# Inner products moved behind half a gate projection, a Tanh table fetched before a wait, and PSUM banks re-dealt around an HGRN2 mixer

**Profiler page.** The page is one execution under the profiler, slowest core; times in us unless marked ns, Lnnn a source line. Parts: engine busy times, 40 slices in busy tenths (PEclk is TensorE's granted clock), DMA queues, the critical chain, the costliest instruction groups (busy, mean ns, idle before and its releaser), DMA issues.

```text
span 3717.2 us, 53190 instructions; the slowest of 8 cores (3709.9 to 3717.2 us)
## 1 busy us (share of the span) xinstructions
PE 3639.4 (98%) x18680; PEld 1739.2 (47%) x18680; DVE 1848.5 (50%) x3218; ACT 1244.9 (33%) x2207; POOL 251.8 (7%) x384
## 2 busy tenths in 40 slices
PE   7999999999999999999999999999999999999998
PEld 2444444444456544444444444444445554444443
DVE  4647623132677775232266575222257777623225
ACT  3325421111577543101143253111147755410103
POOL 0000000000033200000000000000003330000000
PEclk9999999999999999999999999999999999999999
DMA  6455124341112012211245111112111111112212
GB/s 149 71 111 137 35 47 101 57 102 35 35 24 47 24 35 65 61 34 35 43 117 132 38 44 37 35 35 46 35 35 24 31 39 35 35 35 39 41 34 91
DMA packets 74047, 204.94 MB, mean 55 GB/s; under 512 B 4288, under 2 KB 39232, under 8 KB 57664
## 3 DMA queue, kind: packets, MB, share of 16 engines
q0 software_dynamic: 34496, 142.62, 21.0%
q1 hardware_dynamic: 39296, 58.92, 4.8%
HBM read 292.75 MB, written 34.60 MB: 88 GB/s over the span
## 4 chain that ended last, share of the span: by engine, by line
PE 83%; DVE 7%; ACT 6%; issue 2%; DMA 1%; DVEq 0%; ACTq 0%; SPq 0%; POOLq 0%
PE ps L542 33%; PE ps L516 26%; PE ps L477 8%; PE ps L563 6%; PE ps L587 4%; PE ps L464 2%; DVE work L1074 2%; PE ps L491 1%; ACT work L864 1%; DVE hT_sb L942 1%; ACT L864 1%; ACT work L760 1%; DVE work L1089 1%; DVE work L1115 1%; ACT work L840 1%
## 5 line engine op out<-in xcount | busy, mean ns | idle before, releaser
L542 PE MATMUL ps<-hT_sb,slot 128*128 128x512 bf16 x5632 | 1219.2, 379 | 0.0
L516 PE MATMUL ps<-aT_sb,slot 128*128 128x512 bf16 x4864 | 1063.5, 379 | 6.3 <-DVE xT_sb L1009 4.3
L542 PEld LDWEIGHTS ps<-hT_sb,slot 128*128 128x128 bf16 x5632 | 551.1, 98 | 664.5
L516 PEld LDWEIGHTS ps<-aT_sb,slot 128*128 128x128 bf16 x4864 | 475.2, 98 | 578.6 <-issue 10.7
L1018 DVE TENSOR_TENSOR aT_sb<-ps,work 128x512 bf16<-128x512 f32 x352 | 243.0, 691 | 935.8 <-PE ps L542 934.4
L819 ACT ACTIVATE work<-ps 128x512 f32<-128x512 f32 x352 | 210.0, 597 | 1394.1 <-PE ps L542 1385.0
L1009 DVE TENSOR_TENSOR xT_sb<-ps,xT_sb 128x512 f32<-128x512 f32 x640 | 428.0, 687 | 418.5 <-PE ps L516 418.3
L587 PE MATMUL ps<-hT_sb,slot 128*128 128x512 bf16 x1536 | 351.4, 382 | 11.7 <-ACT work L850 8.5
L477 PE MATMUL ps<-hT_sb,slot 128*128 128x512 bf16 x1536 | 344.6, 383 | 7.3 <-DVE hT_sb L942 6.3
L760 ACT ACTIVATE work<-xT_sb 128x512 bf16<-128x512 f32 x432 | 246.4, 620 | 249.0 <-DVE xT_sb L1009 185.0
L942 DVE SCALAR_TENSOR_TENSOR hT_sb<-xT_sb,cst_sb,work 128x512 bf16<-128x512 f32 x368 | 250.0, 745 | 127.4 <-ACT work L771 127.4
(11 more groups left out here) (95 smaller groups left out, 2231.0 us busy)
## 6 DMA issues: line engine op xcount, KB each, us to landing
slot<-wp POOLq DMA_DIRECT2D x108, 1024.0 KB, 8.5
xT_sb<-xT SPq DMA_DIRECT2D x32, 512.0 KB, 9.6
slot<-hat POOLq DMA_DIRECT2D x16, 1024.0 KB, 5.2
outT<-xT_sb SPq DMA_DIRECT2D x32, 512.0 KB, 3.0
slot<-wp POOLq DMA_DIRECT2D x16, 768.0 KB, 8.9
hat<-work SPq DMA_DIRECT2D x32, 256.0 KB, 12.2
hat<-work SPq DMA_DIRECT2D x16, 512.0 KB, 9.1
work<-xT SPq DMA_DIRECT2D x2, 2048.0 KB, 12.3
```

The lines of the kernel that those rows point to most:

```text
L516: mm = e.matmul(ps, lhsT=slot[:, kc, mo * 128:(mo + 1) * 128], rhs=aT[:, kc, tsl(tt)], start=(kc == 0), stop=(kc == nkc - 1))
L542: mm = e.matmul(ps, lhsT=slot[:, kc, co:co + 128], rhs=hT[:, kc, tsl(tt)], start=(kc == 0), stop=(kc == 7))
```

**Timings so far.**

- time, median of 3 runs: 3718.84 us
- the profiled execution's own time: 3718.8 us
- its span on the slowest core: 3717.2 us
- spans of the 8 cores: 3709.9 to 3717.2 us
- PE busy: 3639.4 us (98%)
- DVE, ACT, POOL busy: 1848.5, 1244.9, 251.8 us
- PE's granted clock, mean: 0.995 to 0.996

**Task.**

```python
def hgrn2_mixer(h, w_in, w_out, g_norm, lb):
    q, f, i, og = jnp.split(h @ w_in, 4, axis=-1)
    q = jax.nn.silu(q)
    g = lbf + (1.0 - lbf) * jax.nn.sigmoid(f)      # forget gate
    k = 1.0 - g
    logg = jnp.log(g)
    ...
    o = rmsnorm(o, g_norm)                          # per head, o from the chunked scan below
    o = o * jax.nn.silu(og)
    return o @ w_out

def _gla_chunk_step(state, inp):
    q, k, v, logg = inp
    b = jnp.cumsum(logg, axis=2)
    o_inter = jnp.einsum('bhtk,bhkv->bhtv', q * jnp.exp(b), state)
    attn = jnp.einsum('bhtk,bhsk,bhtsk->bhts', q, k, jnp.exp(dec))
    o_intra = jnp.einsum('bhts,bhsv->bhtv', attn, v)
    new_state = jnp.exp(b_last)[..., None] * state + jnp.einsum('bhsk,bhsv->bhkv', k * jnp.exp(b_last - b), v)
    return new_state, o_inter + o_intra
```

**Patch.** Six edits. In the loop of units, `attend(j - 1, 0)` goes behind `project(j, 2, 0)`; in the tail, `attend(n, 1)` goes behind an output tile. ScalarE applies Tanh to a single column into a scratch tile before it waits for `d_k`, and the small Exp of the decays (`dco`) comes after the large one. GpSimd's decayed states wait for `d_q` too. At the mixer's entrance the last feed-forward output tile and one row of norm sums have banks of their own. At its exit the ring of banks starts at 0 and is widened to 8 banks two token tiles earlier.

```diff
@@ sb(...)
+    tiny = sb("tiny", [128, 2], F32)
@@ out_tile
+            fixed = l == 0 and name == "ffn2" and tt == NT - 1
             for mo in range(4):
                 key = (s, l, name, p, tt, mo)
-                ps = take(("out",) + key, ("o_x", key))
+                ps = take(("out",) + key, ("o_x", key), 4 * p + mo if fixed else None)
@@ hgrn on TensorE, for j in range(NU)
                     turn_k(j - 1)
-                    attend(j - 1, 0)
                 project(j, 2, 0)
                 if j >= 1:
+                    attend(j - 1, 0)
                     attend(j - 1, 1)
                     outer(j - 1, 0)
                 project(j, 2, 1)
@@ the tail
             ring["banks"] = [0, 1, 2, 3]
+            ring["n"] = 0
...
             attend(n, 0)
+            out_tile(sl[1], s, 1, "hgrn", 1, 8, 0)
             attend(n, 1)
-            out_tile(sl[1], s, 1, "hgrn", 1, 8, 0)
...
             square_sums(n)
+            ring["banks"] = list(range(8))
             pe.wait_ge("d_f", (s, 14))
...
             norm_sums((s, "xa1", 2))
-            ring["banks"] = list(range(8))
@@ the step list on TensorE
-                norm_sums((s,) + info)
+                norm_sums((s,) + info, 7 if info == ("mix1", NT - 2) else None)
@@ exps on ScalarE
                 e.activation(out=h_E, in_=h_L, func=AF.Exp, scale=-1.0).then_inc(*inc("a_en", (s, n)))
-                e.activation(out=dco[:, 8 * (n % 2):8 * (n % 2) + 8], in_=dl[:], func=AF.Exp).then_inc(*inc("a_d", (s, n)))
                 act.wait_ge("a_en", (s, n))
                 e.activation(out=h_L, in_=h_L, func=AF.Exp).then_inc(*inc("a_eb", (s, n)))
+                e.activation(out=dco[:, 8 * (n % 2):8 * (n % 2) + 8], in_=dl[:], func=AF.Exp).then_inc(*inc("a_d", (s, n)))
@@ gates on ScalarE
                 act.wait_ge("h_f", (s, j))
+                e.activation(out=tiny[:, 0:1], in_=cc("gn", 0), func=AF.Tanh)
                 if j >= 1:
                     act.wait_ge("d_k", (s, j - 1))
@@ decayed on GpSimd
                         pool.wait_ge("a_d", (s, n))
+                        pool.wait_ge("d_q", (s, n))
```

**Predicted.** The prediction took a loop of waits through Tanh, every 17.80 us, not TensorE alone, to bound the mixer's units. It summed 3718.8 + 11 (loops) - 8 (ends) to about 3722 us, range 3708 to 3737 us.

**Outcome.** Run time stayed within half a per cent, up by 0.20%.

The changed kernel is slower by 0.2%: the ratio to the kernel before is 1.0020, with a 95% interval of 1.0011 to 1.0029, which is no change by the 2% bound. By times that is 3725.75 us against 3718.5 us. The profiled execution took 3728.07 us, its spans are 3719.1 to 3726.5 us, and the granted clock is 0.995 to 0.997.

The account below looks back on a forecast made before the run.

Parts of the forecast that it names:

- the move of the first head's inner products: Between the gate projection's halves, on the loop through Tanh: the products lengthen each unit by about 0.46 us.
- The Tanh table: ScalarE in each unit: the preload returns only about 0.1 us of the 0.33 us the load waits for the decay.
- The term of +11 us for the loops: Loops of units: net +0.36 us a unit, over 15 units and two sequences, +11 us.
- The term of -8 us for the ends: Mixers' ends: new banks and ring start take away TensorE's waits, at most 9.6 us, likely 8.
- the list of waits: TensorE's waits around the second mixer: 3.2 us on entering, 2.2 us in the output projection, 2.0 us for the values' bank.
- The entrance of the second mixer: TensorE's 3.2 us wait on entering the second mixer, counted once as mostly removable.
- waits on VectorE: Output projection: 2.2 us wait for banks VectorE has not released, expected in both sequences, 2 x 2.2 us removable at most.
- the values' bank: Second mixer: TensorE's 2.0 us wait for this bank, counted once as mostly removable.
- The feared lower clock in every unit: TensorE's near 1 us idle lowers its clock: half projections 1.5 us longer in 30 units, about 3767 us; slower chance 0.02.
- 9.6 us of waits at the ends: Mixers' ends: the most the edits could remove, 3.2 + 2.0 + 2 x 2.2 us; likely 8.

**Why the forecast came out right, and where two of its terms were wrong.**

The forecast was 3722 us, a little slower; measured were 3725.75 us and a ratio of 1.0020 (1.0011 to 1.0029). It added 11 us for the loops of units (0.46 us a unit for the moved products, less 0.1 us for the Tanh table fetched early) and took off 8 us for waits at the ends of the mixers.

- **The main cause is the move of the first head's inner products, and it was named rightly.** Tanh of a unit frees the PSUM banks into which the output gate is projected; behind that projection come Silu, a table load, Ln, the scan, Exp, the decay, another load and the next Tanh. That loop, not TensorE's work, sets the length of a unit. Ahead of the gate projection the products filled time in which TensorE waits for Tanh anyway. Between its two halves they lengthen the loop. With the move alone on the kernel before, the interval between two Tanhs went from 17.80 to 18.27 us, against a forecast of 0.46 us, and the ratio was 1.0039; with the move alone taken out of the changed kernel the interval fell from 18.15 to 17.68 us and the ratio from 1.0020 to 0.9981. The move is worth 13.1 to 14.8 us by the medians of these runs, against 13.8 us forecast.
- **The Tanh table returned 0.12 us a unit, as forecast (0.1 us).** ScalarE's edits alone gave an interval of 17.68 us. The load moved from 2.54 us to 2.32 us behind the start of the first Exp, since only 0.33 us of idle time stood ahead of it and the small Exp took part of that, and the one-column Tanh behind it took back 0.11 us. The Trainium skill, "ScalarE: Activation LUTs", section "What ACT_TABLE_LOAD costs", gives about 1283 ns for a load and about 1380 ns more for a drain. The trace agrees with the first (1.28 us in every unit) and shows no such drain here: the load begins 0.02 us after the small Exp ends.
- **The term of +11 us for the loops was too large by about 3 us.** It multiplied the net 0.36 us of a middle unit by 30. Over the two loops the medians of the cores rose by 2.9 and 4.7 us, 7.6 us in all (8.5 us on cores without the lower clock). The first interval of each loop has no inner products in it yet and became 0.22 us shorter, and the two long intervals of the kernel before in its first loop (18.37 and 18.15 us) were no longer than the others in the changed kernel (18.08 and 18.15 us). Against that, the last interval of the second loop grew from 17.80 to 18.44 us. In whole times, ScalarE's edits alone gave 6.7 us where 0.1 us a unit makes 3 us.
- **The term of -8 us for the ends failed.** It took each wait in the list of waits as time that other banks would remove. Outside the two loops the kernel changed by +0.2 us, of which 0.9 us is the mixers' last units, each 0.45 us longer from Tanh to its end. With ScalarE's edits alone it took 3712.1 us, and with the edits at the ends and on GpSimd beside them 3712.6 us, so these gave nothing.
- **The entrance of the second mixer became slower.** It was forecast at -3.2 us, but TensorE waited 3.7 us in the feed-forward output instead, because two tiles in a row got banks 0 and 1; with the old banks put back at the entrance that part was 2.5 us shorter.
- **The exits gave half of what was counted for them.** The forecast was up to -4.4 us for waits on VectorE and -2.0 us for the values' bank. From the last unit's close to the cross-attention's scores, the first exit took 71.0 instead of 72.2 us and the second 70.9 instead of 74.6 us (core medians). Of the second difference 1.7 us is the lower clock, which six of eight cores had there in the kernel before and none in the changed one; the other two took 72.9 us. That leaves 3.2 us of 6.4 for the edits. The ring's new start did remove the wait of 2.0 us, and the banks widened earlier those of 1.4 and 0.7 us. What took time back is the new order of the tail: the second output tile, put ahead of the other head's inner products, waits 1.3 us for VectorE to empty the first tile's bank, and the products behind it 0.7 us for VectorE's mask. The ring's start is not the reason for the 1.3 us: at the first exit the ring stood at bank 0 in the kernel before as well. The tail's order was not tried by itself. TensorE's timeline of the changed kernel at the first exit, core 6, shows the two new waits, and 64 matmuls without a gap where there had been one of 1.4 us:

```profile
1272.24 7.07 PE L518 MATMUL ps<-aT_sb,slot 128*128 128x512 bf16 x32 [1.29 <-DVE xT_sb L1013]
...
1280.72 0.38 PE L629 MATMUL ps<-work 128*128 128x128 bf16 x4 [0.72 <-DVE work L1139]
...
1299.67 13.98 PE L518 MATMUL ps<-aT_sb,slot 128*128 128x512 bf16 x64
```

- **The total came out close partly by luck.** By the parts of the span the loops cost 7.6 us instead of 11, and everything outside them 0.2 us instead of -8. The two errors, of 3.4 and 8.2 us, have opposite signs, and the forecast missed by about 4 us.
- **The feared lower clock in every unit did not come.** TensorE idled 1.17 us at one stretch in each unit, and the following half projection still took 1.89 us for eight matmuls; the granted clock from 1150 to 1240 us was 1.00.

What is left open: how the tail's new order and the ring's new start divide the gain at the exits, why one interval of the kernel before was 18.37 us, and how often a lower clock falls into the first units of a loop and the mixer's ends (below), which was not controlled in any run.

**What to carry to other kernels.**

Before moving work to hide a wait, look for the loop that carries the period of the stage: inner products that stood in a wait cost nothing, and the same 0.46 us inside the loop was paid in nearly every unit, although TensorE is 98% busy in either kernel. A preload ahead of a wait gains at most the idle time that stood ahead of it, here 0.33 us (and in the end 0.12 us) and not the load's 1.28 us. A list of waits is not a list of gains: the edits aimed at 9.6 us of waits at the ends, and other waits there took back what they gained. With banks dealt by a ring, a fixed place is only as good as the ring's position when it is reached, so it has to be worked out for each pass, and the wait that it removes here came back one tile earlier.

**What the runs showed of the hardware.**

After several short waits in a row TensorE can run the following half projection slowly. On core 6 of the kernel before it waited 0.64, 0.73 and 0.43 us within three microseconds in the first full unit, and the eight matmuls behind took 3.40 us instead of 1.89. On core 3 of the same execution TensorE had the same waits (0.64, 0.73 and 0.43 us), the clock stayed at 1.00 and the eight matmuls took 1.89 us: the waits alone do not decide it. Busy time on core 6 in three stretches around it, before, in and behind it (us, then busy us of PE, PEld, DVE, ACT and POOL, PE's granted clock, DMA share, GB/s):

```profile
990.00:998.00 8.00, 7.56 (x38) 3.47 (x36) 5.15 (x8) 4.22 (x6) 0.00 (x0) 1.00 0.00 0
1000.50:1004.00 3.50, 3.41 (x11) 1.22 (x11) 0.46 (x1) 0.86 (x1) 0.00 (x0) 0.55 0.02 5
1010.00:1017.00 7.00, 7.00 (x46) 3.58 (x44) 4.84 (x8) 4.20 (x6) 0.81 (x2) 1.00 0.00 0
```

The granted clock was 0.55 there, which is the lower of the two levels (1.2 GHz) for most of the stretch, and 1.00 on both sides. In the same kernel it came on some cores and not on others: the first loop took 268.1 us on four cores and 269.6 to 269.8 us on the other four. The same happens behind the longer waits at the ends. After the 3.73 us wait in the changed kernel the 24 matmuls behind it took 7.87 us on core 6 and 5.34 us on core 2. In the kernel before TensorE waited 2.0 us for the values' bank at the second mixer's exit. On core 6 the next 32 matmuls took 8.75 us instead of 7.07, most of them at a granted clock of 0.50; the exit was that much longer on six cores (74.6 us) and not on the other two (72.9 us). With ScalarE's edits alone it took 72.9 us on all eight, although the wait was still there. An edge of 1.6 us of this kind is as large as several of the edits studied here. Medians over the cores do not remove it where most cores have it, so cores with it and cores without it have to be compared apart.
